# Peer-expert weights of a decoder step: row masks moved from VectorE to GpSimd, and eight retrieval steps instead of two placed between the groups

## The chip, the cores and the metric

The kernel runs on one core of one Trainium2 chip. Everything is computed in float32. The metric is the device time in microseconds of one execution of the whole program, which is one inference step of a two-layer decoder trunk for two request groups: a prompt of 256 tokens and 8 sequences of 8 tokens each, 320 tokens in all.

## The reference, cut to what matters

After each of the two mixers comes an expert-retrieval channel mixer. It is all that the change touches:

```python
def block(xb):
    q = (xb @ wq).reshape(TOK_BLOCK, PEER_HEADS, D_KEY)
    s1, s2 = scores of both halves of q against 128 keys each
    v1, i1 = lax.top_k(s1, PEER_TOPK); v2, i2 = lax.top_k(s2, PEER_TOPK)
    cand = v1[..., :, None] + v2[..., None, :]            # 16 x 16 sums
    cidx = i1[..., :, None] * N_KEYS + i2[..., None, :]   # expert number
    best, sel = lax.top_k(cand, PEER_TOPK)
    eidx = jnp.take_along_axis(cidx, sel, axis=-1)
    gate = jax.nn.softmax(best, axis=-1)
    act = gelu(einsum('thkd,td->thk', u_tab[eidx], xb))
    return einsum('thk,thkd->td', (gate * act), v_tab[eidx])
```

There are 128 x 128 = 16384 experts, each a row of 1024 numbers in `u_tab` and one in `v_tab`, 8 heads, and 16 chosen experts per head and token. The order of the sums over experts is free.

## The kernel before, in words

The 320 tokens are served in two ways that run beside each other in `stage_experts` (line 2022), once per layer.

**The dense way, for 192 tokens** (`TD`). All experts are applied to all these tokens. In phase U, TensorE multiplies each of 128 blocks of u rows with the tokens (line 2109), and ScalarE writes the gelu of the result into a big array (line 2163). That array, `A` or `expin_big` in the rows, has for each partition x (the first key) the element order y (the second key), then token; `chunk` is its view as (y, token). In phase W, each token gets its 128 x 128 table of gates, and `A` is multiplied by it. In phase V, TensorE multiplies the weighted array with 128 blocks of v rows (line 2145). U, W and V follow each other, since W needs the whole of U and V the whole of W.

**Phase W** handles four tokens a group, 48 groups. A token's table is a product of two one-hot matrices, whose 128 partitions are its 128 choices: `hot_i` has a 1 in the column of the first key, `hot_j` the gate in the column of the second key. Both are pairs of buffers, for even and odd groups, and all lie in the tile `hT`. In a group:

- VectorE makes `hot_i` of four tokens with one comparison of 512 elements (line 2219, semaphore `is_made`), and `hot_j` of two tokens with two instructions of 128 elements (line 2223, `js_made`).
- ScalarE makes `hot_j` of the other two, with two Abs and two Relu instructions (lines 2185 and 2191, `ja_made`).
- TensorE multiplies the pairs into a PSUM bank, `exp_psw` (line 2132, `wmade`). The output is placed by the view `per_token`, so that the four tokens of one y are neighbours.
- VectorE multiplies the four tokens of `A` by that bank, in place (line 2235, `wdone`).

Masks of group k+2 wait for the product of group k, as the buffers are pairs. VectorE's program for a group k is: product of `A`, then masks of k+2.

**The gathered way, for the other 128 tokens.** Each of 128 steps (`gather`, `dot`, `weigh`, `add`, lines 1992 to 2019) has one choice for each of the 128 tokens: GpSimd issues an indirect DMA of 128 rows of u and v (1 MB) into a ring of five buffers (`RING`), VectorE takes the dot products with u (line 2004), ScalarE makes the weight (2009, 2013), and VectorE adds the weighted v of the step before (2018). `gather` of a step waits until its ring buffer has been used up, which is `summed`.

**The order around the change** is written by hand. Of the 128 steps, `STEPS_U` = 58 run in phase U, between the 14 turns of the top-k search (`best_sums`, `experts_of`) that fall there; ScalarE's part of steps and turns is spread over the 128 blocks of U by a list of due times that is scaled to the length of the work. `STEPS_W` = 2 run in phase W, after groups 15 and 31 (`breaks`). The other 68 run in phase V. GpSimd only issues gathers. SyncE loads the u and v blocks, 1 MB for two blocks, into three buffers (`STREAM`).

Of the kernel before, what the change touches and what calls it, by code (L numbers as in the profile page):

```python
# [18 lines left out]
ALU = mybir.AluOpType  # L19
# [4 lines left out]
P = 128  # L24
# [31 lines left out]
NK = 128  # L56
# [4 lines left out]
RING = 5  # L61
STREAM = 3
TD = 192
# [1894 lines left out]
class Expert:  # L1958
# [3 lines left out]
    STEPS_U = 58  # L1962
    STEPS_W = 2
# [58 lines left out]
def stage_experts(nc, m, a, x):  # L2022
# [5 lines left out]
    chunk = A[:].rearrange("p (j t) -> p j t", t=TD)  # L2028
    pairs = NK // 2
# [21 lines left out]
    breaks = {16 * k + 15: x.STEPS_U + k for k in range(x.STEPS_W)}  # L2051
    after_w = x.STEPS_U + x.STEPS_W

    with Stage(nc, m, f"exp{x.layer}") as s:
# [5 lines left out]
        per_token = [b[:].rearrange("p (y u) -> p y u", u=4) for b in psw]  # L2060
# [19 lines left out]
        with nc.Block() as block:  # L2080
# [10 lines left out]
            @block.gpsimd  # L2091
            def _(pool):
                for g in range(max(x.STEPS_Q, 1), x.STEPS_U):
                    x.gather(pool, g - 1 + RING)
                for g in range(x.STEPS_U, after_w):
                    x.gather(pool, g - 1 + RING)
                for g in range(after_w, P):
                    x.gather(pool, g - 1 + RING)

            @block.tensor  # L2100
            def _(pe):
# [21 lines left out]
                for k in range(groups):  # L2123
                    pe.wait_ge(is_made, k + 1)
                    pe.wait_ge(js_made, k + 1)
                    pe.wait_ge(ja_made, k + 1)
                    if k >= 2:
                        pe.wait_ge(wdone, k - 1)
                    else:
                        pe.wait_ge(tkept, 8)  # L2130
                    for u in range(4):
                        ins = pe.matmul(per_token[k % 2][:, :, u], hot_i[k % 2][:, u, :], hot_j[k % 2][:, u, :], start=True, stop=True)  # L2132
                    ins.then_inc(wmade, 1)
# [65 lines left out]
            def _(dve):  # L2199
# [16 lines left out]
                def rows_and_columns(k):  # L2216
                    if k >= 2:
                        dve.wait_ge(wmade, k - 1)
                    dve.tensor_tensor(hot_i[k % 2], m.iota[:].unsqueeze(1).broadcast_to([P, 4, NK]),  # L2219
                                      iT[:, 4 * k:4 * k + 4].unsqueeze(2).broadcast_to([P, 4, NK]), ALU.is_equal).then_inc(is_made, 1)  # L2220
# [7 lines left out]
                rows_and_columns(0)  # L2228
                rows_and_columns(1)
                for k in range(groups):  # L2230
# [3 lines left out]
                    v = chunk[:, :, 4 * k:4 * k + 4]  # L2234
                    dve.tensor_tensor(v, v, per_token[k % 2], ALU.mult).then_inc(wdone, 1)
                    if k + 2 < groups:
                        rows_and_columns(k + 2)
# [246 lines left out]
```

## Time and profile before

| | us |
|---|---|
| median of 3 runs | 2887.95 |
| lowest and highest run | 2884.49, 2894.37 |
| time of the profiled execution | 2887.95 |
| its span | 2886.1 |
| mean granted TensorE clock, as a share of full speed | 0.919 |

The profile is one execution. A time in the rows below counts from the start of the span. Durations of neighbours on one engine can overlap a little, since an instruction starts before the one ahead of it has fully ended; the distance of two starts is what an instruction costs an engine that is never idle. PE is the matmul side of TensorE and PEld its weight loads, DVE is VectorE, ACT ScalarE, POOL GpSimd, SPq the queue of SyncE. A float32 matmul stands as two instructions, so a group of phase W has 8 of them. Times in the first half of the span are those of layer 0, and those above 1500 us of layer 1.

### The profile page before, as it was taken

The page shows a single profiled execution, that of the slowest core. Times are in us where ns is not written, and L with a number is a line of the kernel's source. Part 1 is how long each engine was busy: PE and PEld are TensorE (multiplying, and loading weights), DVE is VectorE, ACT ScalarE, POOL GpSimd, SP SyncE. Part 2 cuts the span into 40 slices and gives each one's busy share as a digit, 9 for nine tenths or more (in the row PEclk, how much of TensorE's full clock was granted, in tenths as well). Part 3 has the DMA queues.
Part 4 walks back from the last instruction along what each step waited for, and adds up shares of the span by engine and source line. Part 5 has one row for each costly group of instructions (what it writes and reads, how often), then busy time and mean ns, then how long its engine had stood idle before and what let it go on. Part 6 is the DMA issues. An engine that isn't in the chain of part 4 may idle for free. (4 is left out here: it accounts for less than half of the span.)

```text
span 2886.1 us, 35447 instructions
## 1 busy us (share of the span) xinstructions
PE 2491.1 (86%) x13616; PEld 2092.3 (72%) x13616; DVE 1517.5 (53%) x3449; ACT 732.3 (25%) x1801; POOL 437.6 (15%) x534
## 2 busy tenths in 40 slices
PE   6957466799999869999989987788999997699997
PEld 4634223579999758999967663365799996699996
DVE  1043222277885697555313563534788757945552
ACT  2134244123332272111021121102233315611111
POOL 1000575001112201212001120000011121021110
PEclk9976677899999999999989987799999999999998
DMA  7655686237889916999623204313488896199992
GB/s 284 234 194 187 212 286 212 109 148 289 340 338 398 426 45 281 426 426 426 261 94 119 90 1 160 146 59 147 163 323 345 352 425 259 70 425 425 424 423 100
DMA packets 103528, 726.86 MB, mean 252 GB/s; under 512 B 13298, under 2 KB 15929, under 8 KB 25409
## 3 DMA queue, kind: packets, MB, share of 16 engines
q1 hardware_dynamic: 56257, 405.82, 35.6%
q0 software_dynamic: 47104, 318.79, 28.1%
q8 instruction: 108, 1.77, 0.2%
q14 instruction: 59, 0.48, 0.0%
HBM read 711.43 MB, written 13.18 MB: 251 GB/s over the span
## 5 line engine op out<-in xcount | busy, mean ns | idle before, releaser
L2109 PE MATMUL exp_ps<-hT,exp_w 128*128 128x192 f32 x4096 | 677.6, 329 | 30.0 <-ACT expin_big L2163 17.1
L2109 PEld LDWEIGHTS exp_ps<-hT,exp_w 128*128 128x128 f32 x4096 | 672.3, 192 | 35.2 <-DMA exp_w<-in_peer_ud_dram 14.4
L2145 PE MATMUL exp_ps<-expin_big,exp_w 128*128 128x192 f32 x4096 | 670.0, 326 | 0.9 <-DMA exp_w<-in_peer_vd_dram 0.6
L2145 PEld LDWEIGHTS exp_ps<-expin_big,exp_w 128*128 128x128 f32 x4096 | 665.1, 190 | 6.1 <-DMA exp_w<-in_peer_vd_dram 5.0
L1998 POOL DMA_INDIRECT expin_uv<-in_peer_uv_dram,expin_expert x256 | 254.8, 995 | 1736.8 <-DVE expin_otok L2018 1315.6
L2004 DVE CUSTOM_DVE_ANT_0 expin_uv<-expin_uv,expin_htok 128x1024 f32<-128x1024 f32 x256 | 313.1, 1224 | 387.2 <-DMA expin_uv<-in_peer_uv_dram,expin_expert 385.9
L2018 DVE SCALAR_TENSOR_TENSOR expin_otok<-expin_uv,expin_ws,expin_otok 128x1024 f32<-128x1024 f32 x256 | 327.7, 1280 | 9.6 <-ACT expin_ws L2013 9.4
L2009 ACT ACTIVATE expin_acts<-expin_dots 128x1 f32<-128x1 f32 x256 | 51.4, 201 | 732.6 <-DVE expin_dots L2004 732.6
L2132 PE MATMUL exp_psw<-hT 128*128 128x128 f32 x768 | 117.9, 304 | 75.5 <-DVE hT L2219 42.6
L356 PE MATMUL ssd_in_ps<-hT,ssd_in_w 128*128 128x320 f32 x640 | 174.2, 436 | 0.0
L356 PE MATMUL peer_q_ps<-hT,expin_big 128*128 128x320 f32 x512 | 146.4, 445 | 26.9 <-DMA expin_big<-in_peer_wq_pk_dram 26.9
L2132 PEld LDWEIGHTS exp_psw<-hT 128*128 128x128 f32 x768 | 103.4, 211 | 89.9 <-DVE hT L2219 65.1
L2163 ACT ACTIVATE expin_big<-exp_ps 128x192 f32<-128x192 f32 x256 | 81.8, 328 | 333.2 <-PE exp_ps L2109 332.9
L356 PEld LDWEIGHTS ssd_in_ps<-hT,ssd_in_w 128*128 128x128 f32 x640 | 122.5, 192 | 51.3 <-issue 1.2
L356 PEld LDWEIGHTS peer_q_ps<-hT,expin_big 128*128 128x128 f32 x512 | 98.7, 195 | 69.6 <-ACT hT L321 27.9
L944 PE MATMUL atts_psz<-atts_kp,atts_qb 128*32 128x512 f32 x192 | 52.0, 956 | 76.2 <-DMA atts_kp<-in_cache_kT_dram,atts_rows 76.2
L356 PE MATMUL ab_in_ps<-hT,ab_in_w 128*128 128x320 f32 x320 | 89.9, 440 | 6.3 <-DMA ab_in_w<-in_ab_w_in_pk_dram 6.3
L944 PEld LDWEIGHTS atts_psz<-atts_kp,atts_qb 128*32 128x32 f32 x192 | 10.0, 146 | 108.3 <-issue 108.3
L2191 ACT ACTIVATE hT<-hT,choice_hot 128x128 f32<-128x128 f32 x192 | 84.0, 484 | 8.8 <-PE exp_psw L2132 1.4
L356 PEld LDWEIGHTS ab_in_ps<-hT,ab_in_w 128*128 128x128 f32 x320 | 61.0, 193 | 31.7 <-ACT hT L321 6.4
L2013 ACT ACTIVATE expin_ws<-expin_acts,expin_gate 128x1 f32<-128x1 f32 x256 | 75.4, 295 | 8.4
L921 POOL DMA_INDIRECT atts_kp<-in_cache_kT_dram,atts_rows x64 | 73.2, 1144 | 19.5 <-issue 19.2
(375 smaller groups left out, 2555.7 us busy)
## 6 DMA issues: line engine op xcount, KB each, us to landing
exp_w<-in_peer_ud_dram SPq DMA_DIRECT2D x128, 1024.0 KB, 7.7
exp_w<-in_peer_vd_dram SPq DMA_DIRECT2D x128, 1024.0 KB, 9.7
norm_w<-in_ada_pk_dram SPq DMA_DIRECT2D x12, 2048.0 KB, 8.4
attp_w<-in_ada_pk_dram SPq DMA_DIRECT2D x12, 2048.0 KB, 8.3
ssd_in_w<-in_ssd_w_in_pk_dram SPq DMA_DIRECT2D x20, 1024.0 KB, 4.8
expin_big<-in_peer_wq_pk_dram SPq DMA_DIRECT2D x16, 1024.0 KB, 4.9
ab_in_w<-in_ab_w_in_pk_dram SPq DMA_DIRECT2D x10, 1024.0 KB, 10.3
state_h<-in_state_ssmT_dram SPq DMA_DIRECT2D x8, 1024.0 KB, 4.8
```

Of the source, the lines that this page charges most:

```text
L356: ins = pe.matmul(ps[i % 2][j][:, 0:T], self.wt[i % 2][:, c, j * P:(j + 1) * P], src[:, c, :], start=(c == 0), stop=(c == kcn - 1))
L921: pool.indirect_dma_start(self.kp[b % 2][:, j, :], None, table, bass.IndirectOffsetOnAxis(ap=self.rows[:, b * PAGES + j:b * PAGES + j + 1] ...
L944: ins = pe.matmul(self.psz[half][self.QUAD * g:self.QUAD * (g + 1), :], self.qb[:, b, c, :], self.kp[b % 2][:, 4 * half:4 * half + 4, c * ...
L1998: pool.indirect_dma_start(self.slot(g)[:], None, self.table, bass.IndirectOffsetOnAxis(ap=self.expert[:, g:g + 1], axis=0)).then_inc(self. ...
L2004: dve.tensor_tensor_reduce(self.slot(g)[:, 0:D], self.slot(g)[:, 0:D], self.htok[:], 1.0, 0.0, ALU.mult, ALU.add, self.dots[:, g % 2:g % 2 ...
L2013: act.mul(self.ws[:, g % 2:g % 2 + 1], self.acts[:, g % 2:g % 2 + 1], self.gate[:, g:g + 1]).then_inc(self.weighed, 1)
L2018: dve.scalar_tensor_tensor(out=self.otok[:], in0=self.slot(g)[:, D:2 * D], scalar=self.ws[:, g % 2:g % 2 + 1], in1=self.otok[:], op0=ALU.m ...
L2109: ins = pe.matmul(ps[j % 6][:, 0:TD], wt[n % STREAM][:, u * D + c * P:u * D + (c + 1) * P], m.hT[:, c, 0:TD], start=(c == 0), stop=(c == K ...
L2132: ins = pe.matmul(per_token[k % 2][:, :, u], hot_i[k % 2][:, u, :], hot_j[k % 2][:, u, :], start=True, stop=True)
L2145: ins = pe.matmul(acc[c // 2][:, (c % 2) * TD:(c % 2 + 1) * TD], wt[n % STREAM][:, u * D + c * P:u * D + (c + 1) * P], chunk[:, j, :], sta ...
L2163: act.activation(chunk[:, j, :], ps[j % 6][:, 0:TD], ACT.Gelu).then_inc(ukept, 1)
L2191: ins = act.activation(hot_j[k % 2][:, 2 + u, :], apart_j[:, u, :], ACT.Relu, bias=gT[:, t:t + 1], scale=ngT[:, t:t + 1])
```

## The change

Four things change in `stage_experts` and in two constants of `Expert`.

1. `hot_i` is made by GpSimd, by four instructions of 128 elements with a scalar from each partition, instead of one VectorE instruction of 512. GpSimd's program now alternates: six groups of masks, then one gather, eight times.
2. TensorE writes the four tokens of a group one after the other in the PSUM bank, so that a token's 128 numbers are neighbours.
3. VectorE's product runs over (token, y) instead of (y, token). In PSUM it still reads 512 neighbours; in `A` neighbouring elements are now 192 numbers (768 bytes) apart, where before each four were neighbours.
4. `STEPS_U` is 46, `STEPS_W` is 8, with breaks after groups 5, 11, 17, ..., 47. Phase V keeps 74 steps.

```diff
-    STEPS_U = 58
-    STEPS_W = 2
+    STEPS_U = 46
+    STEPS_W = 8
...
+    by_token = A[:].rearrange("p (j t) -> p t j", t=TD)
...
-    breaks = {16 * k + 15: x.STEPS_U + k for k in range(x.STEPS_W)}
+    breaks = {6 * k + 5: x.STEPS_U + k for k in range(x.STEPS_W)}
...
-        per_token = [b[:].rearrange("p (y u) -> p y u", u=4) for b in psw]
...
-                for g in range(x.STEPS_U, after_w):
-                    x.gather(pool, g - 1 + RING)
+                pool.wait_ge(umade, NK)
+                pool.wait_ge(tkept, 8)
+                for k in range(groups):
+                    if k >= 2:
+                        pool.wait_ge(wmade, k - 1)
+                    for u in range(4):
+                        t = 4 * k + u
+                        ins = pool.tensor_scalar(hot_i[k % 2][:, u, :], m.iota[:], iT[:, t:t + 1], None, ALU.is_equal)
+                    ins.then_inc(is_made, 1)
+                    if k in breaks:
+                        x.gather(pool, breaks[k] - 1 + RING)
...
-                        ins = pe.matmul(per_token[k % 2][:, :, u], hot_i[k % 2][:, u, :], hot_j[k % 2][:, u, :], start=True, stop=True)
+                        ins = pe.matmul(psw[k % 2][:, u * NK:(u + 1) * NK], hot_i[k % 2][:, u, :], hot_j[k % 2][:, u, :], start=True, stop=True)
...
-                def rows_and_columns(k):
+                def columns(k):
                     if k >= 2:
                         dve.wait_ge(wmade, k - 1)
-                    dve.tensor_tensor(hot_i[k % 2], m.iota[:].unsqueeze(1).broadcast_to([P, 4, NK]),
-                                      iT[:, 4 * k:4 * k + 4].unsqueeze(2).broadcast_to([P, 4, NK]), ALU.is_equal).then_inc(is_made, 1)
...
-                    v = chunk[:, :, 4 * k:4 * k + 4]
-                    dve.tensor_tensor(v, v, per_token[k % 2], ALU.mult).then_inc(wdone, 1)
+                    v = by_token[:, 4 * k:4 * k + 4, :]
+                    dve.tensor_tensor(v, v, psw[k % 2][:].rearrange("p (u y) -> p u y", y=NK), ALU.mult).then_inc(wdone, 1)
```

VectorE's program around the first break of phase W in layer 0, before the change. L2235 is the product of `A`, L2219 the row masks, L2223 the column masks, L2004 and L2018 the step:

```order
L2235 TENSOR_TENSOR expin_big<-expin_big,exp_psw 128x128x4
L2219 TENSOR_TENSOR hT<-iota,choice_cand 128x512
L2223 TENSOR_SCALAR hT<-iota,choice_cand_67,choice_hot 128x128 x2
L2004 ISA expin_uv_3206,expin_dots<-expin_uv_3206,expin_htok 128x1024
L2004 ISA expin_dots 128x1
L2018 SCALAR_TENSOR_TENSOR expin_otok<-expin_uv_3205,expin_ws,expin_otok 128x1024
L2235 TENSOR_TENSOR expin_big<-expin_big,exp_psw 128x128x4
```

The same place after the change, where the lines are numbered anew (L2242 the product, L2230 the column masks):

```order
L2242 TENSOR_TENSOR expin_big<-expin_big,exp_psw 128x4x128
L2230 TENSOR_SCALAR hT<-iota,choice_cand_67,choice_hot 128x128 x2
L2004 ISA expin_uv_3204,expin_dots<-expin_uv_3204,expin_htok 128x1024
L2004 ISA expin_dots 128x1
L2018 SCALAR_TENSOR_TENSOR expin_otok<-expin_uv_3203,expin_ws,expin_otok 128x1024
L2242 TENSOR_TENSOR expin_big<-expin_big,exp_psw 128x4x128
```

The row masks have left VectorE's program; the step stands after every sixth product instead of every sixteenth.

GpSimd's program in phase W of layer 0: the last three of the gathers that stood there without masks (-), and the start of what stands there now (+). L1998 are the gathers, L2102 the new masks, 24 instructions for six groups:

```order
-L1998 DMA expin_uv_3207<-in_peer_uv_dram,expin_expert 128x2048
-L1998 DMA expin_uv_3203<-in_peer_uv_dram,expin_expert 128x2048
-L1998 DMA expin_uv_3204<-in_peer_uv_dram,expin_expert 128x2048
+L2102 TENSOR_SCALAR hT<-iota,choice_cand 128x128 x24
+L1998 DMA expin_uv_3203<-in_peer_uv_dram,expin_expert 128x2048
+L2102 TENSOR_SCALAR hT<-iota,choice_cand 128x128 x24
+L1998 DMA expin_uv_3204<-in_peer_uv_dram,expin_expert 128x2048
+L2102 TENSOR_SCALAR hT<-iota,choice_cand 128x128 x24
+L1998 DMA expin_uv_3205<-in_peer_uv_dram,expin_expert 128x2048
```

Masks now stand behind a gather, and a gather behind masks, in one queue that is worked in order.

## Rows read from the trace of the kernel before

**Rows 1.** Page, part 1: busy us, share of the span, instructions.

```profile
PE 2491.1 (86%) x13616; PEld 2092.3 (72%) x13616; DVE 1517.5 (53%) x3449; ACT 732.3 (25%) x1801; POOL 437.6 (15%) x534
```

**Rows 2.** Windows: stretch, length, busy us of five engines, PEclk, DMA share, GB/s.

```profile
1034.00:1047.00 13.00, 6.83 (x33) 6.44 (x34) 9.50 (x20) 9.19 (x26) 0.93 (x1) 0.74 0.25 82
```

**Rows 3.** Timeline of PE, layer 0: start, us, engine, instruction, idle before.

```profile
653.32 216.25 PE L2109 MATMUL exp_ps<-hT,exp_w 128*128 128x192 f32 x1312 [5.50 <-DMA exp_w<-in_peer_ud_dram]
...
1002.34 0.38 PE L2116 MATMUL exp_psw<-ident,expin_ij 128*128 128x128 f32 x2
...
1103.29 334.45 PE L2145 MATMUL exp_ps<-expin_big,exp_w 128*128 128x192 f32 x2048
```

**Rows 4.** Page, part 5: the matmuls of phase U in both layers.

```profile
L2109 PE MATMUL exp_ps<-hT,exp_w 128*128 128x192 f32 x4096 | 677.6, 329 | 30.0 <-ACT expin_big L2163 17.1
```

**Rows 5.** The products L2235 of layer 0, then of layer 1: min/median/max ns, first and last start.

```profile
L2235 DVE TENSOR_TENSOR expin_big<-expin_big,exp_psw x48: 675/678/689, 1007.4 to 1099.8; 128x512 f32<-128x512 f32 x48
...
L2235 DVE TENSOR_TENSOR expin_big<-expin_big,exp_psw x48: 677/679/689, 2420.1 to 2511.6; 128x512 f32<-128x512 f32 x48
```

**Rows 6.** Timeline of phase W, a group and the first break.

```profile
1032.07 0.68 DVE L2235 TENSOR_TENSOR expin_big<-expin_big,exp_psw 128x512 f32<-128x512 f32 x1
1032.25 1.13 PE L2132 MATMUL exp_psw<-hT 128*128 128x128 f32 x8 [0.58 <-DVE hT L2219]
1032.66 0.68 DVE L2219 TENSOR_TENSOR hT<-iota,choice_cand 128x512 f32<-128x512 f32 x1
1033.27 0.60 DVE L2223 TENSOR_SCALAR hT<-iota,choice_cand,choice_hot 128x128 f32<-128x128 f32 x2
1033.78 0.68 DVE L2235 TENSOR_TENSOR expin_big<-expin_big,exp_psw 128x512 f32<-128x512 f32 x1
...
1035.49 1.22 DVE L2004 CUSTOM_DVE_ANT_0 expin_uv<-expin_uv,expin_htok 128x1024 f32<-128x1024 f32 x1
...
1036.63 1.28 DVE L2018 SCALAR_TENSOR_TENSOR expin_otok<-expin_uv,expin_ws,expin_otok 128x1024 f32<-128x1024 f32 x1
...
1037.19 0.68 ACT L2185 ACTIVATE hT<-iota,choice_sc 128x128 f32<-128x128 f32 x2
...
1038.67 0.69 ACT L2185 ACTIVATE hT<-iota,choice_sc 128x128 f32<-128x128 f32 x2
1038.68 0.93 POOL L1998 DMA_INDIRECT expin_uv<-in_peer_uv_dram,expin_expert  x1 [34.68 <-DVE expin_otok L2018]
...
1038.88 3.75 PE L2132 MATMUL exp_psw<-hT 128*128 128x128 f32 x16 [5.51 <-ACT hT L2191]
...
1040.97 0.69 DVE L2235 TENSOR_TENSOR expin_big<-expin_big,exp_psw 128x512 f32<-128x512 f32 x1 [3.06 <-PE exp_psw L2132]
```

**Rows 7.** Groups of POOL by form: busy us, mean ns.

```profile
L1437 POOL TENSOR_TENSOR scan_lm<-after,dta 128x512 f32<-128x512 f32 x16 | 16.7, 1049 | 45.0 <-PE scan_psA L1380 41.7 <-POOLq L1171 3.3
...
L913 POOL TENSOR_SCALAR atts_pt_f<-atts_pt_f,rowid 128x64 f32<-128x64 f32 x1 | 0.3, 313 | 0.1
L485 POOL TENSOR_SCALAR_AFFINE_SELECT ident<-ident 128x128 f32<-128x128 f32 x1 | 0.3, 294 | 0.2 <-POOL ident L484 0.2
```

**Rows 8.** Groups of DVE by form.

```profile
L1069 DVE TENSOR_TENSOR_SCAN atts_suffix<-atts_e,atts_none 96x1088 f32<-96x1088 f32 x8 | 19.4, 2420 | 0.3
...
L568 DVE TENSOR_REDUCE headmask<-setup_own 96x256 f32<-96x768 f32 x1 | 1.0, 1029 | 0.0
```

**Rows 9.** L1492, the DVE product beside the GpSimd product L1437, in the timeline.

```profile
1680.81 1.12 DVE L1492 TENSOR_TENSOR scan_dec<-scan_dec,scan_cbm 128x512 f32<-128x512 f32 x1 [0.32 <-ACT scan_dec L1424]
```

**Rows 10.** Gathers of phases W and V in layer 0, the first of V, and its end.

```profile
L1998 POOL DMA_INDIRECT expin_uv<-in_peer_uv_dram,expin_expert x66: 932/935/1991, 1038.7 to 1389.0; - x66
...
1103.60 1.17 POOL L1998 DMA_INDIRECT expin_uv<-in_peer_uv_dram,expin_expert  x1 [30.56 <-DVE expin_otok L2018]
...
1405.69 2.67 DVE L2018 SCALAR_TENSOR_TENSOR expin_otok<-expin_uv,expin_ws,expin_otok 128x1024 f32<-128x1024 f32 x2
...
1438.42 2.69 DVE L2245 SCALAR_TENSOR_TENSOR xT<-exp_ps,mod,xT 128x192 f32<-128x192 f32 x8 [30.07 <-PE exp_ps L2150]
```

More of the change, by code:

```diff
@@ L2227, in _ @@
                 dve.wait_ge(tkept, 8)
-                rows_and_columns(0)
-                rows_and_columns(1)
+                columns(0)
+                columns(1)
                 for k in range(groups):
@@ L2233, in _ @@
                         dve.wait_ge(ukept, NK)
-                    v = chunk[:, :, 4 * k:4 * k + 4]
-                    dve.tensor_tensor(v, v, per_token[k % 2], ALU.mult).then_inc(wdone, 1)
+                    v = by_token[:, 4 * k:4 * k + 4, :]
+                    dve.tensor_tensor(v, v, psw[k % 2][:].rearrange("p (u y) -> p u y", y=NK), ALU.mult).then_inc(wdone, 1)
                     if k + 2 < groups:
-                        rows_and_columns(k + 2)
+                        columns(k + 2)
                     if k in breaks:
```

## The prediction, made before the changed kernel was run

> **What bounds the kernel now.** I read the page first: TensorE is busy for 86% of the span, VectorE for 53%, GpSimd for 15% [rows 1]. A share of the span does not say what a phase is worth, so I went on to the timeline of TensorE in layer 0 [rows 3]. Phase U begins at 653.32 and the transposes that open phase W at 1002.34; phase V begins at 1103.29 and its 2048 matmul instructions take 334.45 us without a gap. Phase U has the same 2048 instructions, so of its 349.0 us some 14.6 are stall. Between U and V lie 101 us in which TensorE does little: this is phase W. It exists once per layer, and a microsecond in it is a microsecond of the kernel, since V waits for all of `wdone`.
>
> In W the first product of `A` starts at 1007.4 and the last at 1099.8, so 47 intervals take 92.4 us; in layer 1 they take 91.5 [rows 5]. The timeline shows what an interval is made of [rows 6]. Product, row masks, column masks and the next product start at 1032.07, 1032.66, 1033.27 and 1033.78 on VectorE: 0.59 + 0.61 + 0.51 = 1.71 us, with no idle time noted. So VectorE is the bound there, and 47 x 1.71 = 80.4 us of the 92.4 are its pace. TensorE needs 1.13 us a group. ScalarE's pairs, when nothing holds them, start 1.48 apart (1037.19 and 1038.67).
>
> The other 12 us are the two breaks. After the product at 1033.78 the next one starts at 1040.97: 7.19 us in place of 1.71, so 5.5 more, although the step itself takes VectorE only 1.14 (1035.49 to 1036.63) plus about 1.28. The rest is refilling: ScalarE is held until the dot product is there, restarts at 1037.19, TensorE gets its masks at 1038.88 after 5.51 us idle, and its two groups take 3.75 us where two at full pace would take 2.26. The granted clock is 0.74 in the stretch from 1034 to 1047 [rows 2], a mixture of the levels 2.4 and 1.2 GHz, and it had idled before.
>
> **The change part by part.** The sum is made against the profiled execution, 2887.95 us (2886.1 of span and 1.85 around it), which is also the median of the three runs.
>
> *Row masks leave VectorE.* Its work in a group falls by 0.61 us to 1.10 (0.51 + 0.59). That doesn't become the new pace: ScalarE's 1.48 is next, then whatever GpSimd needs. GpSimd's comparison of 128 elements isn't in the trace. Nearest rows [rows 7]: the only TensorScalar, with a scalar per partition, takes 0.313 us for 64 elements; a select over 128 elements takes 0.294; a product of 512 with two inputs takes 1.049, so 2.05 ns per element with its overhead in it. Low bound: four of 0.294, 1.18 us a group, below ScalarE's pace. From the other side: 0.313 plus 64 more elements at 2.05 ns is 0.444, four of them 1.78. The high bound adds that GpSimd and VectorE hold each other up. That they do so is seen in the scan: a VectorE product of 512 elements beside a GpSimd product took 1.12 us [rows 9], where L2235, of the same length, takes 0.68 [rows 5]; and the gather's issue takes 1.17 us beside a busy VectorE [rows 10] against the usual 0.93. If both column masks, 0.34 us each by their first (0.60 for two, overlapped), stop GpSimd altogether, a group costs 1.78 + 0.7 = 2.5 us. I take 1.8, the TensorScalar row with the dearer slope, because that row is the same operation on the same engine and some hold-up is likely.
>
> The Trainium skill, "SBUF — State Buffer", section "Who interferes with whom", says that a VectorE tensor_scalar in a two-port mode and a GpSimd instruction shut each other out for its whole length. That speaks against this change, since VectorE keeps its column masks. The rows do not settle it for this pair; by that rule the high bound would hold, and that is a rival below.
>
> So the pace of a group goes from 1.71 to 1.8: about nothing is gained by the move, even where all goes on undisturbed.
>
> *Eight breaks instead of two.* This is the main term. After the change the break is also longer, because GpSimd's queue is worked in order: the row masks of group k+1 stand behind the gather, and the gather waits for `summed` of VectorE's step. Before, the gather waited alone, and nobody but the ring waited for it. Counted from the start of the product at a break, with the distances of rows 6: column masks at 0.59, dot product at 1.10, addition at 2.24, its end at 3.52. The gather is issued 0.77 after that end (1038.68 against 1036.63 + 1.28), at 4.29, and takes 0.93: 5.22. Four row masks: 7.02. TensorE 0.1 later, and its first group at the low clock 2.05 (1038.88 to 1040.97 less the hand-over): 9.2 us to the next product, where ScalarE's own path, 0.6 shorter than before, would have allowed 6.6. Then five more intervals at 1.8; the low clock of the next two groups (3.75 us for two) is about hidden in them. A cycle of six groups is 9.2 + 9.0 = 18.2 us.
>
> Phase W in the new order: five intervals to group 5 (9.0), then seven cycles to group 47 (127.4). The break behind group 47 delays no product. Together 136.4 us against 92.4 and 91.5: **+44.0 and +44.9**. With the low bound the pace is ScalarE's 1.48, the cycle 8.6 + 7.4 = 16.0, the phase 119.4, so +27 and +28. With the high bound the cycle is 9.9 + 12.5 = 22.4, the phase 169.3, so +77 and +78.
>
> *Twelve steps fewer in phase U.* U loses stall only, since its matmuls stay. TensorE waits there for ScalarE, which stands behind a `weigh` whose dot product is late: 17.1 us in both layers [rows 4]. With 46 steps the due times are stretched by 293/257 (14 turns of 8.5 and 58 or 46 steps of 3.0), so ScalarE asks later for fewer products. I take that these 17.1 vanish and a little of the pipeline's restart with them: **-10 in each layer**. Bounds: all 14.6 can't go, as the first blocks wait for DMA; 13 at most, 5 at least, if a third of the waits is replaced by ones for the exp of the later turns.
>
> *Six steps more in phase V.* There VectorE ends before TensorE: the last addition starts after 1405.69, and it idles 30.07 us until the end of the matmuls [rows 10]. That idle time is the cover. Gathers in V set its pace: 64 of them, the first at 1103.60, the last at 1389.0, so 285.4 / 63 = 4.53 us each. After the change 71 are issued there (one for the break behind group 47 and six more), 7 x 4.53 = 31.7 us. The cover is eaten whole: **+2 in each layer**, bounds 0 (the last weight blocks are loaded by then and leave bandwidth) and +6.
>
> *TensorE's contiguous output and the product's new order.* The first shortens at most the 1.13 us a group on an engine that waits; I put nothing. The second: one VectorE row reads elements 1 KB apart, L568, at 1.029 us for 768 elements, or 1.34 ns each with overhead [rows 8], no dearer than the product now (0.68 / 512 = 1.33). No row writes at such a step. The dearest streaming row is the scan, 2.420 us for 1088, 2.2 ns each; at that the product takes 1.2 us and VectorE's group 1.7, still under 1.8. Then only the seven break chains grow, by 0.5 each. I take 0, with +4 a layer as the bound.
>
> The Trainium skill, "SBUF — State Buffer", section "Door 1: The DMA port swizzle", says that each access which crosses into a new line of 16 bytes pays a penalty, and here each element does. L568 shows next to none for reads.
>
> **The sum:** 2887.95 + (44.0 + 44.9) - 20 + 4 = 2961 us. All low ends: 2887.95 + 55 - 26 = 2917. All high ends: 2887.95 + 155 - 10 + 12 + 8 = 3053.
>
> **The rivals.**
>
> *The shared path makes GpSimd the bound* (or the strided product does the same to VectorE). A group costs 2.5 us everywhere in W: 2887.95 + 155 - 20 + 4 = 3027. For it speaks the stretched product of rows 9; against it that the column masks fill only 0.6 us of a group, so GpSimd can work in the rest. Above 1.8 us a group it decides.
>
> *The breaks cost only VectorE's own time.* This ends on the other side. If freeing VectorE lets masks run far enough ahead that a break costs the step's 2.35 us and no refilling, W takes 47 x 1.48 + 7 x 2.35 = 86.0 us, 6 less than now; with U's 13 that is 19 a layer, 2850. It decides from a surplus of 4.7 us a break: (92.4 + 12 - 2 - 69.6) / 7. The measured surplus is 5.5 without GpSimd in the chain, and buffers in pairs let nobody run further ahead. That speaks against it.
>
> *The terms cancel.* GpSimd at its low bound, the clock stays up because the idle stretches are shorter, and U gives 13: then some 4.7 to 5.5 a break, within 8.7 us of 2888.
>
> *The strided product costs twice or more but hides in part:* about 2980.
>
> **How the numbers follow.** Forecast 0.66 (2961, its own range 2925 to 3000); GpSimd as the bound 0.13 (3027); strided product in part 0.08 (2980); breaks cheap 0.06 (2850); cancelling 0.07 (2888). A measurement of this kernel tells about 0.3%, 8.7 us, from no change. Faster 0.06, same 0.07, slower 0.87. The range leaves out the two last cases and the upper half of the second: 2908 to 3035.
>
> **What would show it.** In the trace of the changed kernel: products in W at 1.8 us, and each sixth interval near 9.2, with GpSimd's masks ahead of TensorE's wait (releaser the row masks, not ScalarE); 48 products spanning some 136 us; the mean of GpSimd's TensorScalar near 0.44 us, and stretched where column masks lie beside it; no wait of phase U on ScalarE; VectorE's idle time before L2245's successor near zero; a lower granted clock in W. The prediction is wrong if the sixth interval stays at 7.2 or less, if the masks take under 0.3 us, or if phase V grows by more than 6.

## The result and the profile after

The changed kernel takes 3019.04 us (median of 4 runs, 3011.42 to 3021.51) against 2886.29 (median of 4 runs of the kernel before): ratio 1.045, 95% interval 1.0428 to 1.0472. Its profiled execution took 3020.66 us with a span of 3018.9.

The timeline of TensorE in layer 0 gives the phases, as [rows 3] did for before (start, us, engine, instruction, idle ahead of it):

```profile
658.44 335.84 PE L2118 MATMUL exp_ps<-hT,exp_w 128*128 128x192 f32 x2048 [5.38 <-DMA exp_w<-in_peer_ud_dram]
...
994.11 0.38 PE L2125 MATMUL exp_psw<-ident,expin_ij 128*128 128x128 f32 x2
...
1169.98 333.86 PE L2154 MATMUL exp_ps<-expin_big,exp_w 128*128 128x192 f32 x2048
```

Phase U takes 335.7 us (349.0 before), phase V what it took, and the gap between them is 175.9 us (100.9 before). The products of `A` in both layers (min/median/max ns, first and last start) answer to [rows 5]:

```profile
L2242 DVE TENSOR_TENSOR expin_big<-expin_big,exp_psw x48: 1257/1292/1319, 1001.0 to 1165.9; 128x512 f32<-128x512 f32 x48
...
L2242 DVE TENSOR_TENSOR expin_big<-expin_big,exp_psw x48: 1256/1296/1319, 2475.9 to 2641.2; 128x512 f32<-128x512 f32 x48
```

They span 164.9 and 165.3 us instead of 92.4 and 91.5, and one takes 1.29 us instead of 0.68. GpSimd's masks, and what waits for them, over both layers:

```profile
L2102 POOL TENSOR_SCALAR hT<-iota,choice_cand x384: 592/600/721, 996.4 to 2638.8; 128x128 f32<-128x128 f32 x192
its engine sat idle before it (us, times) until:
  ACT choice_hot L2186: 14.7, 2
who waited for it (us, times):
  PEld exp_psw L2141: 191.3, 96
  PE exp_psw L2141: 166.9, 96
```

A mask is 0.60 us. TensorE waited for masks 96 times, once for each of the 2 x 48 groups. Between two breaks the products of layer 0 follow each other by 2.28 us on the average, single ones by 1.7 to 3.3. TensorE's clock is lower in W, as forecast: over the products of layer 0 the granted clock is 0.64 of full speed, before it was 0.91. That does not set the pace between the breaks, since a group takes TensorE 2.08 us at its low level and it then still waits for the next masks. The second break, from the product ahead of it to the product behind it:

```profile
1033.99 1.26 DVE L2242 TENSOR_TENSOR expin_big<-expin_big,exp_psw 128x512 f32<-128x512 f32 x1
1035.16 0.59 DVE L2230 TENSOR_SCALAR hT<-iota,choice_cand,choice_hot 128x128 f32<-128x128 f32 x2
1035.67 1.22 DVE L2004 CUSTOM_DVE_ANT_0 expin_uv<-expin_uv,expin_htok 128x1024 f32<-128x1024 f32 x1
...
1036.81 1.28 DVE L2018 SCALAR_TENSOR_TENSOR expin_otok<-expin_uv,expin_ws,expin_otok 128x1024 f32<-128x1024 f32 x1
...
1038.87 1.03 POOL L1998 DMA_INDIRECT expin_uv<-in_peer_uv_dram,expin_expert  x1 [6.38 <-DVE expin_otok L2018]
1039.92 2.36 POOL L2102 TENSOR_SCALAR hT<-iota,choice_cand 128x128 f32<-128x128 f32 x4
...
1042.34 2.08 PE L2141 MATMUL exp_psw<-hT 128*128 128x128 f32 x8 [8.63 <-POOL hT L2102]
1044.45 1.29 DVE L2242 TENSOR_TENSOR expin_big<-expin_big,exp_psw 128x512 f32<-128x512 f32 x1 [6.36 <-PE exp_psw L2141]
```

The chain is the one that was forecast: addition, gather 0.78 us behind its end, masks behind the gather, TensorE at its low clock (2.08 us a group), product. From product to product it takes 10.46 us; forecast were 9.2. Two links are clearly longer: the dot product starts 1.68 after the product instead of 1.10, because the product is longer, and the four masks take 2.4 us instead of 1.8. Before, this interval was 7.19 us [rows 6]. The cycle of six groups takes 21.6 us (products behind a break at 1022.83 and 1044.45).

The end of phase V in layer 0, then in layer 1, answers to the last of [rows 10]:

```profile
1504.52 2.69 DVE L2252 SCALAR_TENSOR_TENSOR xT<-exp_ps,mod,xT 128x192 f32<-128x192 f32 x8 [0.33 <-PE exp_ps L2159]
...
2985.32 2.69 DVE L2252 SCALAR_TENSOR_TENSOR xT<-exp_ps,mod,xT 128x192 f32<-128x192 f32 x8 [3.22 <-PE exp_ps L2159]
```

Of some 30 us in which VectorE waited for the last matmuls, 0.3 and 3.2 are left.

So the spans differ by 132.8 us: 72.5 + 73.8 in the products of W and -13.3 and -10.6 in U. Phase U starts 5.1 us later in layer 0, ahead of every changed instruction; among the runs below this start lies between 645.67 and 660.98, so that part is scatter. The two ends of W make up the rest. From the transposes to the first product it is 1.8 us longer in layer 0 and 0.5 in layer 1 (6.9 against 5.1 and 6.4). From the start of the last product to the first matmul of V it is 4.1 and 6.1 us instead of 3.5.

### The profile page after: what moved, and what is told of

The parts are those of the page before. It is cut to its first block and busy times, and to the rows that moved or that the text cites. A ratio compares the mean times of both kernels' runs of the same rounds, so it can differ in the third digit from the quotient of the medians.

```text
span 3018.9 us, 35737 instructions
## 1 busy us (share of the span) xinstructions
PE 2544.7 (84%) x13616; PEld 2137.8 (71%) x13616; DVE 1530.6 (51%) x3353; ACT 734.6 (24%) x1801; POOL 665.4 (22%) x918
## 5 line engine op out<-in xcount | busy, mean ns | idle before, releaser
L1998 POOL DMA_INDIRECT expin_uv<-in_peer_uv_dram,expin_expert x256 | 256.4, 1002 | 1684.7 <-DVE expin_otok L2018 1254.6
L2004 DVE CUSTOM_DVE_ANT_0 expin_uv<-expin_uv,expin_htok 128x1024 f32<-128x1024 f32 x256 | 313.1, 1223 | 362.4 <-DMA expin_uv<-in_peer_uv_dram,expin_expert 361.1
L2018 DVE SCALAR_TENSOR_TENSOR expin_otok<-expin_uv,expin_ws,expin_otok 128x1024 f32<-128x1024 f32 x256 | 328.0, 1281 | 51.3 <-ACT expin_ws L2013 51.1
L2141 PE MATMUL exp_psw<-hT 128*128 128x128 f32 x768 | 175.0, 399 | 166.9 <-POOL hT L2102 166.9
L2141 PEld LDWEIGHTS exp_psw<-hT 128*128 128x128 f32 x768 | 150.4, 292 | 191.3 <-POOL hT L2102 191.3
L2102 POOL TENSOR_SCALAR hT<-iota,choice_cand 128x128 f32<-128x128 f32 x384 | 226.1, 607 | 15.1 <-ACT choice_hot L2186 14.7
L2242 DVE TENSOR_TENSOR expin_big<-expin_big,exp_psw 128x512 f32<-128x512 f32 x96 | 123.8, 1289 | 131.6 <-PE exp_psw L2141 131.3
## 6 DMA issues: line engine op xcount, KB each, us to landing
ab_in_w<-in_ab_w_in_pk_dram SPq DMA_DIRECT2D x10, 1024.0 KB, 10.2
```

The costliest lines, as they stand in the source:

```text
L1998: pool.indirect_dma_start(self.slot(g)[:], None, self.table, bass.IndirectOffsetOnAxis(ap=self.expert[:, g:g + 1], axis=0)).then_inc(self. ...
L2004: dve.tensor_tensor_reduce(self.slot(g)[:, 0:D], self.slot(g)[:, 0:D], self.htok[:], 1.0, 0.0, ALU.mult, ALU.add, self.dots[:, g % 2:g % 2 ...
L2018: dve.scalar_tensor_tensor(out=self.otok[:], in0=self.slot(g)[:, D:2 * D], scalar=self.ws[:, g % 2:g % 2 + 1], in1=self.otok[:], op0=ALU.m ...
L2102: ins = pool.tensor_scalar(hot_i[k % 2][:, u, :], m.iota[:], iT[:, t:t + 1], None, ALU.is_equal)
L2141: ins = pe.matmul(psw[k % 2][:, u * NK:(u + 1) * NK], hot_i[k % 2][:, u, :], hot_j[k % 2][:, u, :], start=True, stop=True)
L2242: dve.tensor_tensor(v, v, psw[k % 2][:].rearrange("p (u y) -> p u y", y=NK), ALU.mult).then_inc(wdone, 1)
```

## The experiments

Theory: the new time is GpSimd's masks, slow by themselves, in one queue with the gathers. Rival: the masks are slow because VectorE's instructions shut GpSimd out, or because of the strided product. Each ratio below is against runs of the kernel before that were taken in the same session (medians 2882.05, 2881.74, 2886.18 and 2883.34 us).

**One part alone.** Breaks alone, on the kernel before:

```diff
-    STEPS_U = 58
-    STEPS_W = 2
+    STEPS_U = 46
+    STEPS_W = 8
-    breaks = {16 * k + 15: x.STEPS_U + k for k in range(x.STEPS_W)}
+    breaks = {6 * k + 5: x.STEPS_U + k for k in range(x.STEPS_W)}
```

> The kernel before with 46 steps in U and 8 in W, nothing else. Theory of slow GpSimd masks: the breaks alone cost what they cost in the trace of before, 5.5 us over the pace of 1.71. Products in W span 47 x 1.71 + 7 x 5.5 = 119 us a layer (before 92), U loses its stall as in the changed kernel (-13 and -10 us). Time 2887 + 54 - 24 = about 2917 us. Theory of cheap breaks (only VectorE's own 2.4 us each): span 97 us, time about 2874 us.

Measured: 2918.06 us, ratio 1.0116 (1.0069 to 1.0163). Products in W span 119.3 and 119.6 us, as expected. Eight breaks cost 1.2% even with the masks on VectorE: a break takes 7.20 us where an interval takes 1.71, so it costs over twice VectorE's own 2.4 us. The rest is the refilling that rows 6 show.

Masks alone, on the kernel before (two breaks, old order; the GpSimd loop of the change):

```diff
+                        ins = pool.tensor_scalar(hot_i[k % 2][:, u, :], m.iota[:], iT[:, t:t + 1], None, ALU.is_equal)
...
-                    dve.tensor_tensor(hot_i[k % 2], m.iota[:].unsqueeze(1).broadcast_to([P, 4, NK]),
-                                      iT[:, 4 * k:4 * k + 4].unsqueeze(2).broadcast_to([P, 4, NK]), ALU.is_equal).then_inc(is_made, 1)
```

> The kernel before with only the row masks moved to GpSimd: two breaks, the old layout. Theory of slow GpSimd masks: four of 0.59 us make 2.36 us a group, 47 x 2.36 = 111 us and two breaks of some 7 us more: span of the products 125 us, time 2887 + 65 = about 2952 us. Theory that masks are slow only because the strided product and the column masks stretch them: with the old product (0.68 us) they fall to about 0.45 us, a group to 1.8 us, span 99 us, time about 2902 us.

Measured: 2955.17 us, ratio 1.0248 (1.021 to 1.0286); products span 123.0 and 123.8 us. Its masks, by line:

```profile
L2102 POOL TENSOR_SCALAR hT<-iota,choice_cand 128x128 f32<-128x128 f32 x384 | 224.0, 601 | 2.1 <-ACT choice_hot L2186 2.0
```

The mean is 601 ns with the product at 0.69 us: the strided product does not stretch the masks.

The new order alone, on the kernel before:

```diff
-                        ins = pe.matmul(per_token[k % 2][:, :, u], hot_i[k % 2][:, u, :], hot_j[k % 2][:, u, :], start=True, stop=True)
+                        ins = pe.matmul(psw[k % 2][:, u * NK:(u + 1) * NK], hot_i[k % 2][:, u, :], hot_j[k % 2][:, u, :], start=True, stop=True)
...
-                    v = chunk[:, :, 4 * k:4 * k + 4]
-                    dve.tensor_tensor(v, v, per_token[k % 2], ALU.mult).then_inc(wdone, 1)
+                    v = A[:].rearrange("p (j t) -> p t j", t=TD)[:, 4 * k:4 * k + 4, :]
+                    dve.tensor_tensor(v, v, psw[k % 2][:].rearrange("p (u y) -> p u y", y=NK), ALU.mult).then_inc(wdone, 1)
```

> The kernel before with only the new order of output and product. VectorE's group becomes 0.61 + 0.51 + 1.18 = 2.30 us, and two breaks of 5 more: products span 47 x 2.30 + 10 = 118 us (before 92), time 2883 + 52 = about 2935 us. If the order of TensorE's output had been worth something, the span would be under 115.

Measured: 2943.79 us, ratio 1.0208 (1.0179 to 1.0237); span 118.7 and 119.6 us. The order that I had put at nothing costs 2% where VectorE is the bound. The neighbours in TensorE's output gain nothing: at the high clock a group takes it 1.13 us here, as before.

**One part taken back, from the changed kernel.** Row masks back on VectorE, the gathers alone on GpSimd:

> The changed kernel with the row masks back on VectorE, in one instruction, and the gathers alone in GpSimd's queue. VectorE's group is then 0.61 + 0.51 + the strided product's 1.18 = 2.30 us; breaks 5.5 us over the pace. Cycle 19.3 us, products span 147 us, time 3019 - 2 x 18 = about 2983 us. If the strided product is long only beside GpSimd's masks (1.29 us falls to 0.68 without them), the pace is 1.71, the span 119 and the time about 2920 us.

Measured: 2968.92 us, ratio 1.0302 (1.0261 to 1.0342); span 146.8 and 145.9 us, the product still 1.29 us with no mask on GpSimd. So the product's length is its own.

Old order of output and product:

> The changed kernel with the old order of output and product (four tokens of one y neighbours). If GpSimd's masks are the bound, the product's 1.29 us is hidden except in the break chains: cycle of six groups 21.6 - 0.6 = 21.0 us, products span 159 us (changed kernel 165), time 3019 - 12 = about 3007 us. If the product's length holds up GpSimd or the pace, the span falls to 130 us or less and the time to about 2950 us.

Measured: 2994.14 us, ratio 1.0386 (1.0344 to 1.0429); span 157.8 and 157.5 us, 7 to 8 less than the changed kernel. The time fell by more than these; its phase U starts at 650.30 instead of 658.44, which is the scatter named above.

Steps and breaks as before (58, 2, after groups 15 and 31):

> The changed kernel with 58 and 2 steps and breaks after groups 15 and 31: masks on GpSimd and the strided product stay. GpSimd's pace 2.36 us: 47 x 2.36 = 111 us and two breaks of 7.5: products span 126 us against 165 with eight breaks; phase U gets its stall back. Time 2883 + 2 x 34 + 4 = about 2955 us. If the strided product and the masks together cost more than the larger of them, the span is 135 or more.

Measured: 2962.49 us, ratio 1.0271 (1.0244 to 1.0299); span 125.5 and 126.9 us. Masks alone gave 123.0: with GpSimd at 2.3 us a group the strided product is all but hidden.

Together, the span of the products in W in layer 0, in us:

| | old order | new order |
|---|---|---|
| masks on VectorE, 2 breaks | 92.4 | 118.7 |
| masks on GpSimd, 2 breaks | 123.0 | 125.5 |
| masks on VectorE, 8 breaks | 119.3 | 146.8 |
| masks on GpSimd, 8 breaks | 157.8 | 164.9 |

Each of the three parts alone costs 26 to 31 us a layer. Order and masks don't add, as they load different engines and the larger counts; breaks add to either, and most (35 to 39) where the masks stand in the gathers' queue.

**The queue.** The changed kernel, with the gather of a break moved behind the masks of the next two groups:

```diff
-                    if k in breaks:
-                        x.gather(pool, breaks[k] - 1 + RING)
+                    if k - 2 in breaks:
+                        x.gather(pool, breaks[k - 2] - 1 + RING)
+                for k in (groups - 2, groups - 1):
+                    if k in breaks:
+                        x.gather(pool, breaks[k] - 1 + RING)
```

> The changed kernel with the gather of a break moved in GpSimd's queue behind the row masks of the two next groups. If the in-order queue is what makes the break long (theory), the next product comes after ScalarE's path, about 7.1 us instead of 9.3, and the masks for the groups behind it are ready: cycle of six groups 18 to 19 us instead of 21.6, products span 140 to 146 us instead of 165, time 3019 - 2 x 22 = about 2975 us. If the queue order doesn't matter (GpSimd's total work is the bound, 6 x 2.36 + 1.0 = 15.2 us a cycle, and ScalarE sets the break), the cycle stays at 21.6 and the time at 3019.

Measured: 2975.84 us, ratio 1.0324 (1.0299 to 1.0349); span 142.5 and 141.7 us. The break in its timeline, from the product at 1034.22:

```profile
1034.22 1.27 DVE L2245 TENSOR_TENSOR expin_big<-expin_big,exp_psw 128x512 f32<-128x512 f32 x1 [1.45 <-PE exp_psw L2144]
...
1039.28 1.02 POOL L1998 DMA_INDIRECT expin_uv<-in_peer_uv_dram,expin_expert  x1 [1.62 <-DVE expin_otok L2018]
1039.52 3.75 PE L2144 MATMUL exp_psw<-hT 128*128 128x128 f32 x16 [5.33 <-ACT hT L2203]
...
1041.60 1.30 DVE L2245 TENSOR_TENSOR expin_big<-expin_big,exp_psw 128x512 f32<-128x512 f32 x1 [3.10 <-PE exp_psw L2144]
```

TensorE now waits for ScalarE again and starts two groups 0.24 us after the gather is issued; the interval is 7.38 us instead of 10.46. The order in the queue is worth 3.1 us a break, some 22 us a layer. The masks of the next groups now run beside VectorE's step, and this has a price of its own:

```profile
L2102 POOL TENSOR_SCALAR hT<-iota,choice_cand x384: 590/596/1866, 999.1 to 2598.0; 128x128 f32<-128x128 f32 x192
```

Eighteen of the 384 masks take 1.33 to 1.87 us, and each of them lies beside VectorE's step, 14 beside its dot product and its addition and four beside the addition alone, instructions that read two operands from SBUF. No other mask takes over 0.72 us.

**Probes.** In the idle time at the end of phase V of the kernel before, extra instructions that nothing else uses:

> The kernel before, with probes in the 30 us at the end of phase V in which VectorE and GpSimd have nothing to do: first GpSimd alone compares 64, 128, 256 and 512 elements, twice; then VectorE alone multiplies 512 elements by a PSUM bank with both SBUF sides in runs of four neighbours, only the output at steps of 64 bytes, only the input so, both so, and the output at steps of 8 bytes; then five masks of 128 on GpSimd beside seven column masks on VectorE. Theory that GpSimd's masks are slow by themselves: 128 elements take 0.59 us alone, 64 some 0.35, 512 some 2.2 (4 to 5 ns each), and beside the column masks they grow by less than 0.1. Theory of the shared path: alone 0.35 to 0.45 us, beside column masks 0.6 or more. For the product: if the step costs on both sides alike, 0.68 us becomes 0.95 with one side strided and 1.29 with both; if only writes or only reads cost, one of the two alone gives 1.29.

By form on GpSimd, mean of one in ns behind the comma; two of each size were issued, and L2109 are the masks beside column masks:

```profile
L2109 POOL TENSOR_SCALAR expin_uv<-iota,choice_cand 128x128 f32<-128x128 f32 x5 | 2.9, 603 | 4.1 <-DVE expin_uv L2268 4.1
L2104 POOL TENSOR_SCALAR hT<-hT,choice_cand 128x512 f32<-128x512 f32 x1 | 1.6, 1551 | 0.0
L2104 POOL TENSOR_SCALAR hT<-hT,choice_cand 128x256 f32<-128x256 f32 x1 | 0.9, 911 | 0.0
L2104 POOL TENSOR_SCALAR hT<-hT,choice_cand 128x128 f32<-128x128 f32 x1 | 0.6, 591 | 0.0
L2104 POOL TENSOR_SCALAR hT<-hT,choice_cand 128x64 f32<-128x64 f32 x1 | 0.4, 431 | 0.0
```

A lone comparison of 128 takes 591 ns, 271 fixed and 2.5 per element (I had expected a steeper slope and got the value at 128 right). Beside VectorE's column masks it takes 603. That decides between the two: the masks are slow by themselves, and column masks barely hold them up. VectorE's products in the same probe and in a second one:

```profile
1408.29 0.69 DVE L2264 TENSOR_TENSOR expin_uv<-expin_uv,exp_psw 128x512 f32<-128x512 f32 x1 [7.13 <-POOL hT L2104]
1408.89 1.02 DVE L2265 TENSOR_TENSOR expin_uv<-expin_uv,exp_psw 128x512 f32<-128x512 f32 x1
1409.76 1.00 DVE L2266 TENSOR_TENSOR expin_uv<-expin_uv,exp_psw 128x512 f32<-128x512 f32 x1
1410.68 1.02 DVE L2267 TENSOR_TENSOR expin_uv<-expin_uv,exp_psw 128x512 f32<-128x512 f32 x1
1411.61 0.68 DVE L2268 TENSOR_TENSOR expin_uv<-expin_uv,exp_psw 128x512 f32<-128x512 f32 x1
```

In order: runs of four neighbours; output at steps of 64 bytes; input so; both so; output at steps of 8 bytes. Either side at 64 bytes adds a third of a microsecond, and the second side adds nothing more: both of my cases for the product missed.

> Second set of probes in the idle 30 us at the end of phase V of the kernel before. GpSimd alone: multiply-add of 64 and of 128 elements with one scalar per partition, comparison of 128 with a constant, multiplication of 128 by a scalar per partition, comparison of 128 with one, and a two-input subtraction of 512. If the comparison is what is dear, the multiplications take 0.31 (64) and 0.45 us or less (128) and both comparisons 0.59; if the scalar read from each partition is dear, the comparison with a constant is well under 0.59. VectorE alone: product of 512 with its input from the big array at steps of 768 bytes; in place at 64 bytes; not in place at 256 bytes; output alone at 256 bytes; in place at 256 bytes. The product of the changed kernel took 1.29 us, that at 64 bytes not in place 1.02. If the larger step makes the difference, the first and the 256 byte ones take over 1.02; if being in place does, the two in place take 1.29 and the others 1.0.

```profile
1404.46 1.04 DVE L2272 TENSOR_TENSOR expin_uv<-expin_big,exp_psw 128x512 f32<-128x512 f32 x1 [3.63 <-POOL hT L2108]
1405.42 1.05 DVE L2274 TENSOR_TENSOR expin_uv<-expin_uv,exp_psw 128x512 f32<-128x512 f32 x1
1406.40 1.02 DVE L2275 TENSOR_TENSOR expin_uv<-expin_uv,exp_psw 128x512 f32<-128x512 f32 x1
1407.33 1.02 DVE L2276 TENSOR_TENSOR expin_uv<-expin_uv,exp_psw 128x512 f32<-128x512 f32 x1
1408.21 1.17 DVE L2277 TENSOR_TENSOR expin_uv<-expin_uv,exp_psw 128x512 f32<-128x512 f32 x1
```

In the order of the expectation: input at 768 bytes 1.04; in place at 64 bytes 1.05; both at 256 bytes 1.02; output at 256 bytes 1.02; in place at 256 bytes 1.17. Being in place costs more at the wider step. Step and place together lead towards the 1.29 of the kernel (in place, 768 bytes), which was not probed alone; its last 0.12 stays open.

On GpSimd the second probe gave 0.33 us for multiply-add of 64, 0.38 for multiply-add of 128, 0.56 for a comparison with a constant, 0.61 for a multiplication alone and 0.60 for the comparison:

```profile
1401.33 0.38 POOL L2104 TENSOR_SCALAR hT<-hT,choice_cand 128x128 f32<-128x128 f32 x1
1401.67 0.56 POOL L2105 TENSOR_SCALAR hT<-hT 128x128 f32<-128x128 f32 x1
1402.22 0.61 POOL L2106 TENSOR_SCALAR hT<-hT,choice_cand 128x128 f32<-128x128 f32 x1
1402.82 0.60 POOL L2107 TENSOR_SCALAR hT<-hT,choice_cand 128x128 f32<-128x128 f32 x1
```

The two-input subtraction of 512 took 1.03 us. Neither the comparison nor the scalar from memory explains the 0.6; the form with two operations seemed fast. That was tried in the changed kernel:

```diff
-                        ins = pool.tensor_scalar(hot_i[k % 2][:, u, :], m.iota[:], iT[:, t:t + 1], None, ALU.is_equal)
+                        ins = pool.tensor_scalar(hot_i[k % 2][:, u, :], m.iota[:], iT[:, t:t + 1], 1.0, ALU.is_equal, ALU.mult)
```

> The changed kernel with one edit: GpSimd's masks compare and then multiply by 1.0, two operations instead of one, same result. In the probes the form with two operations (multiply, add) took 0.38 us for 128 elements, those with one operation 0.56 to 0.61, the comparison no more than the multiplication. Theory that the one-operation form is what is slow: a mask falls to 0.38 us, a group to 1.5, and VectorE's column masks and strided product (1.70) become the pace; break chain 9.3 - 0.85 = 8.4; cycle of six groups 8.4 + 5 x 1.8 = 17.4 us; products span 9 + 122 = 131 to 138 us against 165; time 3019 - 2 x 30 = about 2960 us. Theory that comparisons are slow whatever the form: mask 0.59 us or more, span 165, time 3019 us.

Measured: 3068.49 us, ratio 1.0631 (1.0606 to 1.0655), the slowest of all. A mask takes 705 ns (median) and the products span 190.0 us. The idea was wrong: a second operation makes the comparison dearer, and of the forms tried only multiply-add is cheap. Why, stays open; the multiply-add of the probe also had its scalars the other way round, the constant first and the scalar from each partition second, and no run separates that from the operation. The run supports the main theory from the other side: 0.1 us more a mask, 0.4 a group, moves the span by 25 us, 0.53 an interval.

**A better kernel.** Two versions of the kernel before. Without breaks:

```diff
-    STEPS_U = 58
-    STEPS_W = 2
+    STEPS_U = 53
+    STEPS_W = 0
```

> The kernel before with 53 steps in U, none in W and 75 in V. W loses both breaks (-11 us a layer: 47 x 1.71 = 80.4 and a slow start), U most of its stall (-10 us a layer), and V's cover of 30 us is used by 6 more gathers of 4.53 us. Time 2883 - 42 = about 2841 us. If the refilling of a break was not the breaks' but due to the gathers' data, W stays at 92 and the time at about 2862.

Measured: 2847.89 us, ratio 0.9901 (0.987 to 0.9933); span 80.4 and 80.6 us, which is 47 x 1.71. That is 1% faster than the kernel before, with an interval clear of no change, and 7 us short of the forecast, as U got back 6.7 and 6.1 us and not 10 a layer. VectorE idles 1.18 and 0.68 us at the end of V, so the cover is used to the last step.

And with it, two of four row masks on GpSimd:

```diff
+                    for u in range(2, 4):
+                        t = 4 * k + u
+                        ins = pool.tensor_scalar(hot_i[k % 2][:, u, :], m.iota[:], iT[:, t:t + 1], None, ALU.is_equal)
+                    ins.then_inc(ip_made, 1)
...
+                    dve.tensor_tensor(hot_i[k % 2][:, 0:2, :], m.iota[:].unsqueeze(1).broadcast_to([P, 2, NK]),
+                                      iT[:, 4 * k:4 * k + 2].unsqueeze(2).broadcast_to([P, 2, NK]), ALU.is_equal).then_inc(is_made, 1)
```

> No breaks (53, 0 and 75 steps, as in the run without breaks), the old layout, and GpSimd makes two of the four row masks of a group, VectorE the other two in one comparison of 256. GpSimd needs 2 x 0.59 = 1.18 us a group, VectorE 1.71 - 0.27 = 1.44, ScalarE 1.48: ScalarE becomes the bound. Products span 47 x 1.49 = 70 us (without breaks 80.4), time 2848 - 21 = about 2827 us. If GpSimd's and VectorE's masks hold each other up after all, the span stays at 80 and the time at 2848 or more.

Measured: 2829.10 us, ratio 0.9814 (0.9789 to 0.9838), the best kernel of the study; span 71.1 and 70.9 us. Its masks:

```profile
L2103 POOL TENSOR_SCALAR hT<-iota,choice_cand 128x128 f32<-128x128 f32 x192 | 139.2, 737 | 8.1 <-PE exp_psw L2141 2.2 <-ACT choice_hot L2186 2.2
...
L2103 POOL TENSOR_SCALAR hT<-iota,choice_cand x192: 590/712/900, 994.2 to 2448.8; 128x128 f32<-128x128 f32 x192
...
who waited for it (us, times):
  PE exp_psw L2141: 32.4, 87
```

737 ns on the average instead of 591 alone. The mean hides two kinds: 96 masks take 0.82 to 0.90 us, and each of these lies beside VectorE's row masks (L2228, 0.41 us, two inputs in SBUF) for at least 0.33 us; the other 96 take at most 0.60 and share less than 0.06 us with it, though most of them lie beside column masks and the product. So the instruction that holds GpSimd up is VectorE's row mask. I had expected ScalarE to be the bound. At 1.50 us a group GpSimd is at least level with it: TensorE waited for GpSimd's masks in 87 of the 96 groups, and GpSimd had next to no idle time. A third mask would make its part at least 3 x 0.58 = 1.7 us.

## Why the prediction came out as it did

The time lies in the range, and the direction and the path (GpSimd's queue in every break) were right. The forecast of 2961 was too low by 58 us, since the masks were mis-sized and the product's new order was left at zero.

1. *VectorE bound W at 1.71 us a group, ScalarE next with 1.48.* Right: without breaks 80.4 us for 47 intervals, and with half of the row masks gone as well 71.1.
2. *Four masks on GpSimd, 1.8 us a group (1.18 to 2.5).* **This step failed.** Their starts lie 0.58 us apart, 2.31 a group; with the masks alone two breaks of 9.9 and 10.2 us and 45 intervals of 2.29 make the 123.0 measured. The row that I extended [rows 7] was taken for the same operation and is a multiply-add of 64. That form takes 0.33 us at 64 elements and 0.38 at 128, while a comparison takes 0.43 and 0.59. The engine and the instruction were the same, the operation was not. That 2.31 lies within the bounds is luck: the upper one, 2.5, got there only by an addition for the column masks' hold-up, which doesn't occur. Worked out in the prediction's own form, this step alone is worth some 47 us: forty intervals of 2.28 instead of 1.8 and 0.6 us in seven breaks, twice.
3. *The rival of the shared path* had the price (3027 us) and the wrong cause. Beside column masks a mask goes from 591 to 603 ns, so the hold-up for which the prediction cited the Trainium skill is not seen with this pair. The Trainium skill, "SBUF — State Buffer", section "Who interferes with whom", also names a VectorE instruction with two SBUF inputs as one that contends with a GpSimd instruction that reads SBUF. This the split version agrees with, at 0.82 to 0.90 us a mask beside the row mask against 0.60. The evidence that the prediction took from the scan [rows 9] was of this second kind: L1492 has two SBUF inputs too, and in the same trace it takes 0.69 us the two times that GpSimd is done or all but done, and 0.93 to 1.12 beside it. From the kernel before:

```profile
1707.51 1.04 POOL L1437 TENSOR_TENSOR scan_lm<-after,dta 128x512 f32<-128x512 f32 x1 [0.75 <-PE scan_psA L1380]
1708.10 1.00 DVE L1492 TENSOR_TENSOR scan_dec<-scan_dec,scan_cbm 128x512 f32<-128x512 f32 x1 [0.18 <-ACT scan_dec L1424]
...
1711.30 0.69 DVE L1492 TENSOR_TENSOR scan_dec<-scan_dec,scan_cbm 128x512 f32<-128x512 f32 x1 [0.90 <-ACT scan_dec L1424]
```

4. *The break chain, 9.2 us, with GpSimd's in-order queue in it.* Right link by link, and 10.46 in size: 0.6 from the masks, 0.6 from the product, 0.1 from the gather's issue. Taking the queue out of the chain gave 3.1 us a break back.
5. *The product's new order, 0.* **This step failed too**, hidden by step 2. It is 1.29 us instead of 0.68, above the 1.2 I had bounded it with, costs 26 us a layer alone and 7 in the changed kernel. L568 [rows 8] misled: it is a reduction that reads three elements for each output and writes without a wide step, and not a product. The penalty that the prediction quoted and then set aside because of L568 does exist here: a step of 64 bytes or more on the input alone takes the product from 0.69 to 1.00 us and over. With the new order V also starts later: 3.5 us after the start of the last product in every run with the old order, 4.1 to 6.1 with the new. 0.6 of it is the product; the rest stays open.
6. *U: -10 a layer.* Measured -13.3 and -10.6. No wait for ScalarE is left in it.
7. *V: 71 gathers use up the cover.* Right, to 0.3 and 3.2 us of idle time; the two microseconds on top did not show.

With the terms as measured, seven breaks of 10.5 and forty other intervals of 2.28 make 164.7 us for W in layer 0. The sum is 2887.95 + 72.5 + 73.8 - 13.3 - 10.6 = 3010.4; the later start of U (5.1, scatter) and the longer ends of W (2.4 and 3.1) bring it to 3021.0, against 3020.66.

## What to carry to other kernels

A piece of work that is cut into a tight pipeline costs its own length and the refilling: here 2.4 us of VectorE's time cost 5.5, and 8 where a second engine's queue was worked in order behind it. Put such pieces where a long cover is, and measure the cover: 30 us at the end of V were six gathers. Before moving work to an engine, find a row of the same operation on that engine, not only of the same instruction. In a queue that is worked in order, put an instruction that has to wait for the pipeline behind the work which the pipeline needs next.

## What the runs showed of the hardware that I had not expected

On GpSimd, in float32 with 128 partitions, a TensorScalar of 128 elements takes 0.38 us as multiply-add, 0.56 to 0.61 as a comparison or multiplication alone, 0.70 as comparison and multiplication. A comparison costs 271 ns and 2.5 per element, fitted to four sizes from 64 to 512. It is stretched from 0.60 to some 0.87 us beside a VectorE comparison with two inputs in SBUF and to 1.33 to 1.87 beside VectorE's dot product and addition of 1024, but only to 603 ns on the average beside VectorE's column masks.

On VectorE a product of 512 with a PSUM operand takes 0.68 us with runs of four neighbours on both SBUF sides, or with its output at steps of 8 bytes. It takes 1.00 to 1.05 with the input at steps of 64 or 768 bytes, the output at 64 or 256, or both at 64 or 256. In place it takes 1.05 at 64 bytes, 1.17 at 256 and 1.29 at 768.
